# Filler evictions one step later, and the samples' attention spread over both sequences, in an 8-core streaming-encoder layer

## The edit

Two edits. First, the ScalarE eviction of a filler is a step of its own (`evict`), put into the list at the next piece, behind that piece's Z and S and ahead of its scan, and no longer where the projection stands; the stores, the VectorE half of `ga`, the `gate` steps and the loads of values go into a second list, `later`, which is flushed behind the scan and the multiply. Second, the samples' q, k, v, `ga`, their norm and their attention are done with the first sequence for heads 0 to 3, and with the second for heads 4 to 7. The samples' pooling and merge stay with the second sequence.

```diff
+    SAM_NORM = 0 if SAMPLES == "both" and NSEQ == 2 else NSEQ - 1
+    if SAM_NORM < NSEQ - 1:
+        sam_heads = [range(0, 4), range(4, NH)]
...
     late = []
+    later = []
...
+    def flush_evictions():
         while late:
             late.pop(0)()
+    def flush_rest():
+        while later:
+            later.pop(0)()
+    def flush_late():
+        flush_evictions()
+        flush_rest()
...
+    def evict_later(st, *after):
+        def act():
+            if st.kind != "ga":
+                evicted(st.g)
+            add("evict", st=st)
+            later.extend(after)
+        late.append(act)
...
     def m_item(s, j, side, t0, n):
-        g = group("act")
         m = tick("ms") - 1
-        st = add("m", g=g, ...)
-        evicted(g)
-        late.append(lambda: add("mstore", st=st))
+        st = add("m", g=group("act"), ...)
+        evict_later(st, lambda: add("mstore", st=st))
...
     def ga_item(s, h, t0, n, need):
...
-        late.append(mul)
+        evict_later(st, mul)
...
-    def head_pieces(s, h, with_s):
+    def head_pieces(s, h):
         own = []
-        pair = with_s and h % 2 == 1
+        pair = h % 2 == 1 and h in sam_heads[s]
...
-                late.append(lambda: add("gate", ch=ch, n=tick("gate")))
+                late.append(lambda: later.append(lambda: add("gate", ch=ch, n=tick("gate"))))
...
                 add("Z", p=nx, zfree=[])
                 add("S", p=nx)
...
-            flush_late()
+            flush_evictions()
...
             add("scan", p=p, keep=cy, prior=pv)
...
                 plan_mult(m)
...
+            flush_rest()
             drain()
             fill["col"] += cost(p)
             give(...)
```

More of the change, by code:

```diff
@@ L22 @@
 STORE = "sp"
-KCAST = "pool"
+SAMPLES = "both"
+MULTIPLY = "next"
 class Rec:
@@ L169, in add @@
         return st
+    SAM_NORM = 0 if SAMPLES == "both" and NSEQ == 2 else NSEQ - 1
+    if SAM_NORM < NSEQ - 1:
+        sam_heads = [range(0, 4), range(4, NH)]
+    else:
+        sam_heads = [range(0)] * (NSEQ - 1) + [range(NH)]
     units = []
@@ L219, in build_nc @@
     late = []
+    later = []
     tenant = {}
     ring = dict(n=3, at=0)
-    def flush_late():
+    def flush_evictions():
         while late:
             late.pop(0)()
+    def flush_rest():
[4 more added lines that the diff above has]
+        flush_rest()
     def group(eng):
@@ L272, in norm_run @@
             yield ("done", i - 1)
+    def evict_later(st, *after):
[5 more added lines that the diff above has]
+        late.append(act)
     def v_item(s, half, tt, ntok):
-        u = unit("v", s, half)
         g = group("act")
         v = tick("v") - 1
-        add("vproj", g=g, u=u, tt=tt, ntok=ntok, half=half, v=v, need=hT_at[(s, tt)])
-        evicted(g)
-        add("vstore", s=s, tt=tt, ntok=ntok, half=half, v=v, g=g)
+        st = add("vproj", g=g, u=unit("v", s, half), tt=tt, ntok=ntok, half=half, v=v, need=hT_at[(s if ntok == 128 else SAM_NORM, tt)])
+        evict_later(st, lambda: add("vstore", s=s, tt=tt, ntok=ntok, half=half, v=v, g=g))
     def q_item(s, h, tc):
-        g = group("act")
-        add("q", g=g, u=unit("h", s, h), h=h, t0=tc * 512, n=512, need=hT_at[(s, tc * 4 + 3)], dst=qT[h % 2][:, tc * 512:(tc + 1) * 512])
-        evicted(g)
+        st = add("q", g=group("act"), u=unit("h", s, h), h=h, t0=tc * 512, n=512, need=hT_at[(s, tc * 4 + 3)],
+                 dst=qT[h % 2][:, tc * 512:(tc + 1) * 512])
+        evict_later(st)
     def k_item(s, h, tc):
-        g = group("act")
         kc_ = tick("kc")
[L291 to L294, removed]
+        st = add("k", g=group("act"), u=unit("h", s, h), s=s, h=h, t0=tc * 512, n=512, need=hT_at[(s, tc * 4 + 3)], stage=kst[(kc_ - 1) % 2],
+                 kc=kc_, small=False, slot=(kc_ - 1) % 2, dst=kT[h % 2][:, tc * 512:(tc + 1) * 512])
+        evict_later(st, lambda: add("kstore", st=st))
     ga_ev = {}
@@ L305, in mul @@
             add("gamul", st=st)
-        late.append(mul)
+        evict_later(st, mul)
     def qs_item(s, h):
-        g = group("act")
-        add("q", g=g, u=unit("h", s, h), h=h, t0=T, n=DS, need=hT_at[(s, TT)], dst=qTs[h % 4][:, :])
-        evicted(g)
+        st = add("q", g=group("act"), u=unit("h", s, h), h=h, t0=T, n=DS, need=hT_at[(SAM_NORM, TT)], dst=qTs[h % 4][:, :])
+        evict_later(st)
     def ks_item(s, h):
[L314 to L318, removed]
+        st = add("k", g=group("act"), u=unit("h", s, h), s=s, h=h, t0=T, n=DS, need=hT_at[(SAM_NORM, TT)], stage=kss[h % 2], kc=None,
+                 ksc=tick("ksc"), small=True, slot=h % 2, dst=kTs[h % 4][:, 0:DS])
+        evict_later(st, lambda: add("kstore", st=st))
     def m_item(s, j, side, t0, n):
-        g = group("act")
         m = tick("ms") - 1
-        st = add("m", g=g, u=unit("m", s, j // 2), s=s, j=j, side=side, t0=t0, n=n, need=hT_at[(s, TT if n == DS else t0 // 128 + 3)], m=m)
-        evicted(g)
-        late.append(lambda: add("mstore", st=st))
+        st = add("m", g=group("act"), u=unit("m", s, j // 2), s=s, j=j, side=side, t0=t0, n=n,
+                 need=hT_at[(SAM_NORM, TT) if n == DS else (s, t0 // 128 + 3)], m=m)
+        evict_later(st, lambda: add("mstore", st=st))
     v_loads = {}
@@ L333, in build_nc, with head_items @@
     head_ready = {}
-    def head_items(s, h, with_s):
+    def head_items(s, h):
+        with_s = h in sam_heads[s]
         items = []
@@ L345, in head_items @@
         if with_s:
-            items.append(lambda: ga_item(s, h, T, DS, hT_at[(s, TT)]))
+            items.append(lambda: ga_item(s, h, T, DS, hT_at[(SAM_NORM, TT)]))
         final = items.pop()
@@ L350, in end @@
             final()
+            end_unit(("h", s, h))
             flush_late()
-            end_unit(("h", s, h))
             head_ready[(s, h)] = (now("ev_act"), now("kc"), now("ksc"))
@@ L355, in head_items, with v_items @@
         return items
-    def v_items(s, with_s):
+    def v_items(s):
+        with_s = 7 in sam_heads[s]
         items = [lambda tt=tt: v_item(s, 1, tt, 128) for tt in range(TT)]
@@ L452, in plan_attention @@
         others = [[] for h in range(NH)]
-        vi = v_items(s, with_s)
+        vi = v_items(s)
         others[0], others[1] = vi[:len(vi) // 2], vi[len(vi) // 2:]
@@ L459, in plan_attention @@
         others[7] = mi
-        seq = [head_pieces(s, h, with_s) for h in range(NH)]
+        seq = [head_pieces(s, h) for h in range(NH)]
         flat = [p for own in seq for p in own]
@@ L498, in plan_av @@
                 ch.ga = max(ga_ev[(s, hh, gate_t0)] for hh in ((ch.h - 1, ch.h) if ch.sample else (ch.h,)))
-                late.append(lambda: add("gate", ch=ch, n=tick("gate")))
+                late.append(lambda: later.append(lambda: add("gate", ch=ch, n=tick("gate"))))
                 if ch.c == NQ - 1 and ch.h + 2 < NH:
-                    late.append(lambda: v_load(s, ch.h + 2, ch.av))
+                    later.append(lambda: v_load(s, ch.h + 2, ch.av))
             if ch.sample and t.sample == 1:
@@ L522, in plan_attention @@
                 assert not fill["items"]
-                mine = head_items(s, h + 1, with_s) if h + 1 < NH else []
+                mine = head_items(s, h + 1) if h + 1 < NH else []
                 items = []
@@ L566, in plan_attention @@
             clock += cost(p)
-            if j:
-                m = flat[j - 1]
+            if j or MULTIPLY == "own":
+                m = p if MULTIPLY == "own" else flat[j - 1]
                 plan_mult(m)
@@ L579, in plan_attention @@
             give(min(fill["n"], -(-fill["col"] * fill["n"] // fill["all"])))
[L580 to L583, removed]
+        if MULTIPLY == "next":
+            m = flat[-1]
+            plan_mult(m)
+            due.append((clock, lambda: tile_out(m.t)))
+            due.append((clock + LAG, lambda: plan_av(m.t)))
         while due or fill["items"]:
@@ L627, in plan_seq @@
             cl.append((T, DS, 1, False))
-        items0 = head_items(s, 0, ws)
+        items0 = head_items(s, 0)
         def v0(tt):
+            flush_late()
             v_item(s, 0, tt, 128 if tt < TT else DS)
@@ L635, in v0 @@
                 items0.pop(0)()
-                flush_late()
                 items0.pop(0)()
-                flush_late()
         if s == 0:
-            run = norm_run(new_norms(s, ws))
+            run = norm_run(new_norms(s, SAM_NORM == 0))
             done = -1
@@ L650, in plan_seq @@
         else:
-            for tt in range(TT + ws):
+            for tt in range(TT + (0 in sam_heads[s])):
                 v0(tt)
+        flush_late()
         end_unit(("v", s, 0))
@@ L680, in plan_seq @@
             end_unit(("g", s, 3 - gi))
-        nxt = norm_run(new_norms(s + 1, s + 1 == NSEQ - 1)) if s + 1 < NSEQ else iter(())
+        nxt = norm_run(new_norms(s + 1, s + 1 == SAM_NORM)) if s + 1 < NSEQ else iter(())
         merges = []
@@ L775, in new_norms @@
         return rs
+    zeroed = {}
     add("consts")
@@ L781, in build_nc @@
```

(46 more changed lines are left out.)

## What the kernel has to compute

```python
h = rmsnorm(x, norm_g)
q, k, v, ga, u, gb, mg = split_proj(h, w_in)            # 8 heads of 128
att = stick_breaking(q, k, v, q_start)                  # strictly causal
pb  = multi_scale_pool(u, buf, pos_start, w_pool, pool_scale)
y_a = (att * silu(ga)) @ w_br_a;  y_b = (pb * silu(gb)) @ w_br_b
gate = sigmoid(mg);  m = gate[..., :D] * y_a + gate[..., D:] * y_b
x = x + m @ w_out;   y = rmsnorm(x, final_g)

def stick_breaking(q, k, v, q_start):
    z = einsum('bqhd,bkhd->bhqk', q, k) * 128 ** -0.5
    # A[t,s] = sigmoid(z_ts) * prod_{s<j<t} (1 - sigmoid(z_tj)), s < t only
    out = einsum('bhqk,bkhd->bqhd', A, v)
# prompts: 2048 positions, no past; samples: 64 positions after a cache of 4096 keys and values per head
# k, v of prompts and samples and the last 15 rows of u are outputs too
```

## Baseline

| what | before |
|---|---|
| time, median of 3 (lowest to highest) | 2138.15 us (2129.4 to 2144.67) |
| the profiled execution: its time, the span of its slowest core | 2151.49 us, 2149.9 us |
| spans of the 8 cores | 2098.8 to 2149.9 us |
| TensorE matmul busy | 1719.2 us (80%) |
| VectorE busy | 1392.1 us (65%) |
| ScalarE busy | 949.4 us (44%) |
| GpSimd busy | 642.6 us (30%) |
| HBM read and written | 218.17 MB, 85.38 MB |

### One profiled run, no edit

The page is one execution under the profiler, slowest core; times in us unless marked ns, Lnnn a source line. Parts: engine busy times, 40 slices in busy tenths (PEclk is TensorE's granted clock), DMA queues, the critical chain, the costliest instruction groups (busy, mean ns, idle before and its releaser), DMA issues.

```text
span 2149.9 us, 33614 instructions; the slowest of 8 cores (2098.8 to 2149.9 us)
## 1 busy us (share of the span) xinstructions
PE 1719.2 (80%) x8359; PEld 778.6 (36%) x8524; DVE 1392.1 (65%) x1591; ACT 949.4 (44%) x1613; POOL 642.6 (30%) x988
## 2 busy tenths in 40 slices
PE   4877799888988996989887776876777667898796
PEld 2433334333333443433333332333333223443342
DVE  3478688787875864654167766776866776663444
ACT  3566567666663212221365554655655551220202
POOL 3522211111104633133253232222213116634040
PEclk9989778898879998999999888998888879999998
DMA  8778786987766327767499689889989775227664
GB/s 200 146 137 145 124 154 119 159 147 146 133 152 161 52 33 188 252 187 178 149 146 151 127 144 152 157 138 146 155 152 156 143 138 123 30 33 157 187 176 147
DMA packets 461924, 307.50 MB, mean 143 GB/s; under 512 B 329776, under 2 KB 401456, under 8 KB 461744
## 3 DMA queue, kind: packets, MB, share of 16 engines
q1 hardware_dynamic: 373632, 214.35, 43.2%
q0 software_dynamic: 88112, 91.00, 29.4%
HBM read 218.17 MB, written 85.38 MB: 141 GB/s over the span
## 4 chain that ended last, share of the span: by engine, by line
PE 45%; DMA 20%; DVE 11%; issue 10%; ACT 6%; POOL 4%; SPq 3%; DVEq 1%; ACTq 0%; POOLq 0%; another core or an unknown queue 0%
PE psG L904 11%; DMA AT<-AS 10%; PE psO L969 7%; PE psG L912 5%; PE psG L1023 4%; DVE PS L1197 4%; PE psG L995 4%; DMA gates<-mst 3%; PE z L995 3%; PE z L1023 3%; PE z L928 3%; PE psG L895 3%; SPq L1467 3%; DMA o<-xp 2%; DMA xt<-xp 1%
## 5 line engine op out<-in xcount | busy, mean ns | idle before, releaser
L1197 DVE TENSOR_TENSOR_SCAN PS<-om 128x128 bf16<-128x128 f32 (+7 forms) x260 | 348.8, 1342 | 109.6 <-ACT om L1104 100.3
L904 PE MATMUL psG<-hT,W 128*128 128x512 bf16 (+1 forms) x1685 | 387.7, 375 | 16.5 <-DMA W<-w_h 9.8
L1104 ACT ACTIVATE om<-z 128x1024 f32<-128x1024 f32 (+7 forms) x404 | 317.2, 785 | 80.0 <-DVE PS L1197 55.8
L1197 DVE TENSOR_TENSOR_SCAN PS<-om,PS 128x1024 bf16<-128x1024 f32 x136 | 319.1, 2346 | 29.4 <-ACT om L1104 29.1
L1111 ACT ACTIVATE AS<-z 128x1024 bf16<-128x1024 f32 (+7 forms) x404 | 318.7, 789 | 8.0 <-DMA AT<-AS 8.0
L912 PE MATMUL psG<-hT,W 128*128 128x512 bf16 (+1 forms) x1126 | 281.5, 398 | 6.4 <-DVE GAT L1176 3.0
L928 PE MATMUL z<-kT,qT 128*128 128x512 bf16 (+3 forms) x630 | 187.6, 372 | 119.3 <-ACT AS L1111 105.5
L969 PE MATMUL psO<-AT,vtok 128*128 128x512 bf16 (+3 forms) x629 | 157.5, 404 | 101.0 <-DMA AT<-AS 99.0
L904 PEld LDWEIGHTS psG<-hT,W 128*128 128x128 bf16 x1728 | 158.6, 101 | 194.8 <-issue 70.1
L1210 DVE TENSOR_TENSOR AS<-AS,PS 128x1024 bf16<-128x1024 bf16 (+7 forms) x404 | 222.5, 551 | 0.4
L1347 POOL CAST kT<-kst 128x512 bf16<-128x512 f32 x64 | 58.3, 911 | 470.8 <-ACT kst L1073 470.8
(11 more groups left out here) (122 smaller groups left out, 2266.1 us busy)
## 6 DMA issues: line engine op xcount, KB each, us to landing
gates<-mst SPq DMA_DIRECT2D x128, 256.0 KB, 2.8
gt<-gates SPq DMA_DIRECT2D x64, 512.0 KB, 6.7
v_p<-vst POOLq DMA_DIRECT2D x64, 256.0 KB, 3.8
k_p<-kst SPq DMA_DIRECT2D x64, 256.0 KB, 3.4
o<-xp SPq DMA_DIRECT2D x32, 512.0 KB, 4.4
y_p<-o SPq DMA_DIRECT2D x32, 512.0 KB, 2.9
xt<-xp SPq DMA_DIRECT2D x28, 512.0 KB, 7.6
W<-w_h POOLq DMA_DIRECT2D x128, 96.0 KB, 5.9
```

What stands on the lines that cost most here:

```text
L904: ins = e.matmul(st.g.bank[:, 0:st.n], lhsT=Wh[st.u.slot][:, kc, j, :], rhs=hT[:, kc, st.t0:st.t0 + st.n], start=kc == 0, stop=kc == KC - 1)
L1104: e.activation(out=om[p.p % 2][:, 0:L], in_=zb[p.p % 2][:, 0:L], func=AF.Sigmoid, scale=-SCALE).then_inc(s_om, 1)
L1197: e.tensor_tensor_scan(out=P_[:, p.c1:p.c0:-1], data0=src_, data1=src_, initial=init, op0=ALU.mult, op1=ALU.bypass).then_inc(s_sc, 1)
```

## On the chip

Run time went down by 2.5%.

The changed kernel took 2085.59 us (2078.42 to 2089.6) against 2141.36 us of the kernel before in the same comparison: ratio 0.9746, 95% interval 0.9697 to 0.9794. Forecast were 2075 us within 2025 to 2130.

What follows compares the result with a forecast made beforehand. The prediction saw no engine full, only waits following one another round the attention loop, with TensorE close to the bound in the first attention. 2138 - 48 (later steps) - 15 (DMA relief) = 2075 us, range 2025 to 2130.

Steps and rivals of the forecast that it cites:

- the sigmoids now go ahead of the eviction: ScalarE in the two attentions: sigmoids no longer stand behind waits for an earlier merge gate's store, 56.4 and 27.8 us.
- the store also has one step more to land: Merge-gate stores in the attentions: one more step before ScalarE needs the buffer, shrinking the same 56.4 and 27.8 us.
- VectorE's wait for the AV output: Gate multiply ahead of the next scan in both attentions: waits of 47.5 and 67.0 us removed by going later.
- the 198.7 us: Sum of VectorE's AV waits and ScalarE's store waits in both attentions; a quarter was counted as gain, about 48 us.
- The later steps: Evictions and gates moved later in the attention loop: about 48 us gained, a quarter of the waits removed.
- the relief of the DMA engines: Two of four sample head pairs moved from the DMA-laden second attention to the first: 15 us gained.
- TensorE in the first attention: Claimed close to the bound, 118.70 us busy in 130 at 0.79 of full clock, leaving little room for gains.
- Held banks: Price of later evictions: a bank, of three, held some 3 us longer, which can stop TensorE fillers now and then.

## Afterwards

### Why the prediction held in its number, and where it did not in its steps

- **The main cause.** The kernel got faster because a filler's eviction on ScalarE, which may have to wait for its staging buffer's earlier store, no longer stands ahead of the next piece's sigmoids. With the evictions put back behind their projections, and all the rest of the change kept, the kernel took 2125.76 us in place of 2085.59 (mean spans of the cores 2111.1 and 2071.1 us); with the same old order and three and five staging buffers in place of two it took 2085.62 us, though ScalarE stood no less for the merge gates' projections on TensorE (103.9 us against 77.4). In the two attentions together the later evictions took off 24 us (1186.0 to 1161.8 us) and the further buffers, which remove the store waits alone, 35 us (to 1151.4 us). The rest of what the later evictions bring, 12 us, lies ahead of the first attention and is no matter of stores, as told below. In the trace of the kernel before one such store took 8.89 us to land and held up eviction, sigmoid, scan and logits in turn. The Trainium skill, Perfetto Trace Analysis, section Tensor Engine Instruction (MATMUL, LD_WEIGHTS), says of ScalarE, VectorE and GpSimd that their execution queues are "strict FIFO"; that trace agrees, since the sigmoid started at 519.82 us, 0.50 us behind the eviction's start, though its logits had been there since about 516.7 us.
- **Named rightly, for half a wrong reason.** The prediction said that the sigmoids now go ahead of the eviction that may wait for a store, and that the store also has one step more to land. The first held. The second did not: the wait for the merge gates' store was 84.6 us before and 88.1 us after over the whole span, as the store's own issue was moved as well, behind the scan and the multiply (and so behind the tile's transpose in the same queue). The runs fit this: with the samples divided, the wait rose from 93.2 to 114.1 us (means of the cores) when the stores went one step later with the gates and the `ga` multiplies, the evictions staying in their old place, and it was 95.5 us when the evictions followed. The wait stayed as long; one piece's sigmoids more were ahead of it.
- **The step that failed.** The sum counted VectorE's wait for the AV output, 114.5 us in both attentions, among the waits removed, and it was the larger part of the 198.7 us of which a quarter (put at 48 us, though a quarter is 49.7) was taken. The wait did shrink, to 38.5 us, but it was worth nothing: with the gate multiply put back ahead of the scan the kernel took 2085.24 us. Between that kernel and the changed one only the gate moves behind the scan, and VectorE's wait for the AV output falls by 47.3 us (89.6 to 42.3) while its wait for the sigmoid grows by 38.5 us (115.8 to 154.3): the wait mostly passed to another releaser.
- **The sum came out near by two errors that met, and that was luck.** The later steps bring 37 to 40 us (mean spans of the cores: 2117.2 us before and 2079.7 us with the later steps alone; 2111.1 and 2071.1 us with the samples divided), not far from the 48 us forecast, of which the wait for AV was to bring more than half and brought nothing. And 12 to 13 us of it arise ahead of the first attention, where the prediction looked at nothing: the start took 96.0 us before and 84.2 us with the later steps alone, 102.1 and 88.9 us with the samples divided. That part needs the late evictions of q, k and `ga`, since it was absent (100.5 us) when only v and the merge gates were late. It is no matter of stores, since the start also stayed at 101.2 us with the further staging buffers; that it comes from the evictions waiting for their projections among the norms' steps is likely but was not tested. The attentions got back the rest, 29 us of 1190.7 with the samples divided, 21.9 us of it in the second; with the samples undivided the first attention gained nothing (524.6 us before on the four cores with the higher clock, 524.8 us after) and the second 21 us.
- **The division.** Forecast at 15 us for the relief of the DMA engines; alone it measured 2124.14 against 2132.72 us, 9 us (ratio 0.9957, interval 0.9915 to 0.9999), and 6 us by the mean spans, so the term was put too high. The prediction took the relief from a DMA share of 0.97 in the second attention against 0.75 in the first; on the cores with the higher clock the first had 0.81 to 0.84 in that stretch, so there was less room. Over the whole stages the division alone moved the share from 0.80 to 0.88 and from 0.91 to 0.86. That the gain comes from this relief is not shown. The first attention took up nearly what the second gave off, as forecast. The start, which now holds the samples' norm too, grew by 5 to 6 us (96.0 to 102.1, 84.2 to 88.9 us).
- **TensorE in the first attention.** The prediction called it close to its bound, from 118.70 us busy in 130. That was a core at a granted clock of 0.79; the four cores at 0.93 to 0.96 had TensorE busy for 110.7 to 113.1 us of the same stretch, so there was more room than the prediction saw.
- **Held banks.** The prediction priced later evictions with fillers that stop for a PSUM bank. In the changed kernel TensorE's projections waited 31.1 us in all for an eviction to free a bank (9.9 us of it those of the merge gates), in the kernel with the evictions at once 2.3 us. So there is a price, but it did not outweigh the gain. The attentions were 10 us shorter with evictions at once and further staging than with the change (1151.4 and 1161.8 us); whether held banks or the store waits that stayed make up this difference was not separated.
- **The clock.** At equal work the later steps went with a higher granted clock in the second attention, 0.920 of full in place of 0.890 (samples divided in both), and matmul time in it fell from 464.7 to 458.2 us (means of the cores whose records are complete). That is 6.5 us beside the 21.9 us that the stage lost; in the first attention it is 4.3 us beside 7.0 us. Whether a steadier feed raised the clock, or something else did, no run here tells apart.

### What to carry to other kernels

When an in-order engine feeds the critical loop and also empties side work through a small staging ring, put the side work's step behind the loop's next step, or make the ring deep enough that it hardly ever waits. Either brought this kernel to the same time (2085.59 and 2085.62 us), the one with 12 us of it ahead of the attentions, the other in the attentions alone. Whether both together bring more was not tried. Before counting a wait as a gain, ask what its engine will wait for next: a wait that only moves from one releaser to the next is worth nothing. The sum of both waits shows most of it (205.4 us with the gate ahead of the scan, 196.6 us behind it, at the same time of the kernel). Moving a store together with its eviction left the distance to the buffer's next use, and with it the wait, as it was.

### What the runs showed of the hardware

The store of a merge gate (256 KB) lands 2.9 us after its issue at the median, but the tail is long: in the chains of waits the longest took 10.30, 11.76 and 12.81 us (before, the change, evictions at once), with the DMA engines' share at 0.75 to 0.97 in the stretches shown. Two buffers did not cover this and five did (in the kernel with the evictions at once, ScalarE waited 119.7 us for these stores on one core with two buffers, and at most 2 us on any core with five); how much of the waits came from the long stores and how much from evictions that followed closely on each other was not separated. The Trainium skill, Perfetto Trace Analysis, section DMA Instruction — HWDGE (DVE, Sync), warns that the write that signals completion can come surprisingly late "especially when the write target is HBM". The target here is HBM, and the longest stores took about four times the median; which part of that the completion took, no run here shows.

In one execution of the unchanged kernel four cores had a granted clock of 0.84 and four of 0.93 in the same stage, and took 552 and 525 us for it, with VectorE busy about 438 and 435 us. On the cores whose matmul records are complete, matmul time was 473 against 431 us, 42 us more, and the stage took 27 us more: in that stage about two thirds of what the lower clock took from TensorE lengthened it.
